# Block-diagonal gate products of a recurrence: channels reordered so that each 128-channel tile holds one whole block and a third of a shared one

**Trace summary.** How to read it: one execution, slowest core, us unless ns; L and a number is a source line. 1 busy time by engine, 2 the same in 40 slices (tenths; PEclk the granted TensorE clock), 3 DMA queues, 4 the chain that set the end, 5 groups by cost and what they waited for, 6 DMA issues and landing times.

```text
span 2436.2 us, 31659 instructions
## 1 busy us (share of the span) xinstructions
PE 2383.6 (98%) x10925; PEld 1937.0 (80%) x10925; DVE 1946.9 (80%) x1727; ACT 1351.0 (55%) x1273; POOL 724.4 (30%) x402
## 2 busy tenths in 40 slices
PE   8999999999999999999979999999999999999998
PEld 7677788777777887887867888888888888888887
DVE  7687568576875696797369999999999999999995
ACT  4342232334422325434447877778777777777783
POOL 5333352233333532243322222222222222222210
PEclk9999999999999998999989999999999999999998
DMA  6232146222321482331249999999999999999993
GB/s 237 93 113 87 61 130 224 66 70 89 118 82 61 165 336 69 82 110 53 89 144 383 381 378 374 384 374 378 377 377 374 381 375 376 377 377 381 372 374 126
DMA packets 105324, 572.41 MB, mean 235 GB/s; under 512 B 14921, under 2 KB 15081, under 8 KB 55402
## 3 DMA queue, kind: packets, MB, share of 16 engines
q1 hardware_dynamic: 87530, 513.46, 56.1%
q0 software_dynamic: 17424, 57.73, 8.4%
q10 hardware_dynamic: 288, 0.14, 0.0%
HBM read 558.68 MB, written 25.70 MB: 240 GB/s over the span
## 4 chain that ended last, share of the span: by engine, by line
PE 88%; DVE 7%; DVEq 2%; issue 1%; ACT 1%; DMA 1%; ACTq 0%; POOL 0%; POOLq 0%
PE ps L1727 85%; PE ps L1300 2%; DVE scr L2588 1%; DVE scr L2428 1%; DVEq L2590 1%; DMA scr<-in_ada 1%; DVE y_split L2365 1%; PE ps L698 0%; DVE mix L2479 0%; DVE scr L2477 0%; DVE w_split L1464 0%; DVEq L2375 0%; DVE hT L2625 0%; PE ps L767 0%; DVE scr L1009 0%
## 5 line engine op out<-in xcount | busy, mean ns | idle before, releaser
L1464 DVE TENSOR_TENSOR w_split<-raw,w_split 128x2048 fp32r<-128x2048 f32 x384 | 873.7, 2290 | 93.9 <-ACT w_split L1392 83.3
L1727 PE MATMUL ps<-y_split,pieces_split 128*128 128x512 f32 x3600 | 846.2, 395 | 15.9 <-POOLq L2795 7.4
L1392 ACT ACTIVATE w_split<-raw 128x2048 fp32r<-128x2048 f32 x384 | 735.3, 1915 | 161.7 <-PE ps L1727 158.4
L1727 PEld LDWEIGHTS ps<-y_split,pieces_split 128*128 128x128 f32 x3600 | 680.2, 189 | 168.1 <-issue 26.1
L1727 PE MATMUL ps<-w_split,rows_T 128*128 128x512 f32 x3072 | 730.0, 392 | 1.0 <-DVE rows_T L1470 1.0
L1727 PEld LDWEIGHTS ps<-w_split,rows_T 128*128 128x128 f32 x3072 | 575.8, 188 | 120.2 <-DVE rows_T L1470 1.5
L2783 POOL TENSOR_TENSOR pieces_split<-pieces,pieces_split 128x1024 fp32r<-128x1024 f32 x151 | 372.1, 2475 | 649.7 <-ACT pieces_split L2061 519.9
L2061 ACT ACTIVATE pieces_split<-pieces 128x1024 fp32r<-128x1024 f32 x144 | 151.4, 1058 | 427.2 <-PE ps L1727 395.9
L1727 PE MATMUL ps<-w_split,hidden_T 128*128 128x512 f32 x1536 | 358.8, 389 | 1.4 <-DVE hidden_T L1470 1.4
L1727 PEld LDWEIGHTS ps<-w_split,hidden_T 128*128 128x128 f32 x1536 | 288.2, 188 | 61.4 <-DVE hidden_T L1470 1.6
L1552 POOL DMA_INDIRECT acc_rows<-rows,lst x32 | 63.7, 1991 | 318.3 <-ACT rows L1411 318.3
(11 more groups left out here) (299 smaller groups left out, 2040.7 us busy)
## 6 DMA issues: line engine op xcount, KB each, us to landing
raw<-in_w_moe SPq DMA_DIRECT2D x384, 1024.0 KB, 7.2
pieces<-in_pieces SPq DMA_DIRECT2D x181, 512.0 KB, 3.6
scr<-in_ada POOLq DMA_DIRECT2D x48, 512.0 KB, 5.6
scr<-in_ple SPq DMA_DIRECT2D x2, 1536.0 KB, 7.0
acc_rows<-in_zeros POOLq DMA_DIRECT2D x5, 512.0 KB, 10.9
h_rows<-shift_row SPq DMA_DIRECT2D x1, 2052.0 KB
hT<-in_xT SPq DMA_DIRECT2D x8, 256.0 KB, 5.4
h_rows<-scr POOLq DMA_DIRECT2D x4, 512.0 KB, 9.9
```

The costliest lines, as they stand in the source:

```text
L1392: nc.scalar.activation(wsp[:, (p - earlier) % SPLIT, 0], raw[:, p % RAW if raw_at is None else raw_at, :], ACT.Copy).then_inc(high, 3 if p ...
L1464: nc.vector.tensor_tensor(wsp[:, at_, 1], raw[:, p % RAW if raw_at is None else raw_at, :], wsp[:, at_, 0].bitcast(F32), ALU.subtract).the ...
L1727: return pe.matmul(out, lhsT, rhs, start=start, stop=stop)
```

**Timings so far.**

| what | value |
|---|---|
| time, median of 3 runs | 2437.36 us (2436.85 to 2438.86) |
| span of the profiled execution | 2436.2 us |
| TensorE matmul (PE) busy | 2383.6 us, 98% |
| VectorE (DVE) busy | 1946.9 us, 80% |
| ScalarE (ACT) busy | 1351.0 us, 55% |
| GpSimd (POOL) busy | 724.4 us, 30% |
| the chain that ended last | PE 88%, DVE 7%, DVEq 2%, issue 1%, ACT 1%, DMA 1% |

**Computes.**

```python
y = rms_norm(h, mix_norm[i])
proj = y @ w_in[i]
x_lru, g_lru, q, k, v, g_ret, u_sgu, v_sgu, g_sgu = jnp.split(proj, split_points, axis=-1)
lru_out = rg_lru(causal_depthwise_conv(x_lru, lru_conv_w[i], lru_conv_b[i]),
                 lru_w_a[i], lru_b_a[i], lru_w_x[i], lru_b_x[i], lru_lambda[i])
...
mixed = jnp.concatenate([lru_out * jax.nn.silu(g_lru),
                         ret_out * jax.nn.silu(g_ret),
                         sgu_out * jax.nn.silu(g_sgu)], axis=-1)
h = h + mixed @ w_out[i]
```

**Change tried.** The channels of the recurrence are permuted on the host, in every weight and parameter that has them. In a group, tile t now holds block t whole (96 channels) and, on partitions 32t to 32t+31, a third of the group's fourth block. So one product for each tile and gate covers blocks 0 to 2. The fourth block's input is packed by ScalarE, with three copies of 32 partitions, into a tile of 96 rows; one product per gate makes its output, whose 128 columns are used in three thirds. ScalarE takes the tanh of those thirds from two new banks in the A ring (`rs`, `is`, behind r, i of the three tiles), onto the same 32 partitions that the tile's first tanh had filled; it frees both banks after the last. The signal to VectorE that a tile's gates are there is now given after that second part.

```diff
@@ -88,7 +88,7 @@
     out = col(a, "xl0", "xl1", "xl2") + col(v, "gl0") + col(a, "xl3", "xl4", "xl5") + \
         col(v, *(f"gl{i}" for i in range(1, 6)))
     for g, count in ((0, 4), (1, 2)):
-        out += [(f"lru{g}.{w}", False, a, f"i{3 * g + 2}") for w in range(2)]
+        out += [(f"lru{g}.{w}", False, a, f"is{g}") for w in range(2)]
         out += partial(f"v{g}", count, f"v{g}.{ST - 1}")
         out += col(v, *(f"gr{i}" for i in (range(2) if g == 0 else range(2, 6))))
     for h in range(HEADS):
@@ -216,14 +216,21 @@
 PRODUCTS = ((0, 0), (0, 1), (1, 0))
 
 
-def lru_pairs():
-
-    return [(k, m) for m in range(3) for k in range(3)
-            if any(max(k * P, b * LRU_BLOCK) < min((k + 1) * P, (b + 1) * LRU_BLOCK)
-                   and max(m * P, b * LRU_BLOCK) < min((m + 1) * P, (b + 1) * LRU_BLOCK) for b in range(4))]
-
-
-PAIRS = lru_pairs()
+LRU_SHARE = LRU_BLOCK // 3
+
+
+def lru_places():
+
+    out = []
+    for g in range(2):
+        for t in range(3):
+            own = [(4 * g + t) * LRU_BLOCK + i for i in range(LRU_BLOCK)]
+            shared = [(4 * g + 3) * LRU_BLOCK + t * LRU_SHARE + i for i in range(LRU_SHARE)]
+            out += own[:t * LRU_SHARE] + shared + own[t * LRU_SHARE:]
+    return np.array(out)
+
+
+LRU_PLACE = lru_places()
 
 
 def build(nc, io):
@@ -349,6 +356,7 @@
         late_sq = decay.rearrange("p a b -> p (a b)")[:, 2 * S:].rearrange("p (k c n) -> p k c n", k=2, c=2)
         csum, croot = xl[:, 0, 4:4 + CTX], xl[:, 1, 4:4 + CTX]
         vs = vnat[:, :, 0:S]
+        shared_in = [vnat[:, 2 * g:2 * g + 2, S:S + S // 2] for g in range(2)]
 
 
         at = [0]
@@ -403,7 +411,7 @@
         a_order += [f"xl{i}" for i in range(6)]
         v_order += [f"gl{i}" for i in range(6)]
         for g in range(2):
-            a_order += [f"{w}{3 * g + m}" for m in range(3) for w in ("r", "i")]
+            a_order += [f"{w}{3 * g + m}" for m in range(3) for w in ("r", "i")] + [f"rs{g}", f"is{g}"]
             a_order += ["rt"] if g == 0 else []
             a_order += [f"v{g}.{t}" for t in range(ST)]
         v_order += [f"gr{i}" for i in range(6)]
@@ -461,6 +469,7 @@
         y_ready = sem("y_ready")
         pool_turns = sem("pool_turns")
         xc_ready = sem("xc_ready")
+        shared_ready = sem("shared_block_ready")
         th_ready = sem("th_ready")
         ri_ready = sem("ri_ready")
         la_ready = sem("la_ready")
@@ -1841,16 +1850,18 @@
 
                 for g in range(2):
                     pe.wait_ge(xc_ready, layer * 6 + 3 * g + 3)
-                    wbd = [direct(f"lru{g}.{wi}")[:, 0:7 * P].rearrange("p (n m) -> p n m", n=7) for wi in range(2)]
+                    wbd = [direct(f"lru{g}.{wi}")[:, 0:4 * P].rearrange("p (n m) -> p n m", n=4) for wi in range(2)]
                     for m in range(3):
-                        ks = [(n, k) for n, (k, mm_) in enumerate(PAIRS) if mm_ == m]
                         for wi, wn in enumerate(("r", "i")):
                             name = f"{wn}{3 * g + m}"
                             pe.wait_ge(A.free, A.reusable(layer, name))
-                            for j, (n, k) in enumerate(ks):
-                                x = mm(ps[:, A.bank(name), :], wbd[wi][:, n, :], xc[:, 3 * g + k, :],
-                                       j == 0, j == len(ks) - 1)
-                            x.then_inc(A.full, 1)
+                            mm(ps[:, A.bank(name), :], wbd[wi][:, m, :], xc[:, 3 * g + m, :], True,
+                               True).then_inc(A.full, 1)
+                    pe.wait_ge(shared_ready, layer * 2 + g + 1)
+                    for wi, name in enumerate((f"rs{g}", f"is{g}")):
+                        pe.wait_ge(A.free, A.reusable(layer, name))
+                        mm(ps[:, A.bank(name), :], wbd[wi][0:LRU_BLOCK, 3, :], shared_in[g][0:LRU_BLOCK], True,
+                           True).then_inc(A.full, 1)
                     if g == 0:
                         turned_root()
                     natural(lambda t: f"v{g}.{t}", f"v{g}", *((4, 512) if g == 0 else (2, 256)))
@@ -2085,11 +2096,23 @@
                 gate("gl0", 0, 0)
                 for i in range(3, 6):
                     ahead(f"xl{i}")
+
+                def shared_rows(g):
+                    for t in range(3):
+                        act.wait_ge(xc_ready, layer * 6 + 3 * g + t + 1)
+                        part = slice(t * LRU_SHARE, (t + 1) * LRU_SHARE)
+                        nc.scalar.activation(shared_in[g][part], xc[part, 3 * g + t, :].rearrange(
+                            "p (a b) -> p a b", a=2), ACT.Copy)
+                    act.drain().then_inc(shared_ready, 1)
+
+                shared_rows(0)
                 if layer == 0:
                     prep_log()
 
                 for i in range(1, 6):
                     ahead(f"gl{min(i, 4)}")
+                    if i == 1:
+                        shared_rows(1)
                     gate(f"gl{i}", i, i)
 
                 for g in range(2):
@@ -2101,7 +2124,15 @@
                                              bias=par_all[:, layer, PC["b_a"] + i:PC["b_a"] + i + 1]).then_inc(A.free, 1)
                         nc.scalar.activation(tmp[:, m, :], full(A, f"i{i}"), ACT.Tanh, scale=0.5,
                                              bias=par_all[:, layer, PC["b_x"] + i:PC["b_x"] + i + 1]).then_inc(A.free, 1)
+                    act.drain()
+                    for m in range(3):
+                        i, part = 3 * g + m, slice(m * LRU_SHARE, (m + 1) * LRU_SHARE)
+                        nc.scalar.activation(mix[part, 9 + m, :], full(A, f"rs{g}")[part], ACT.Tanh, scale=0.5,
+                                             bias=par_all[part, layer, PC["b_a"] + i:PC["b_a"] + i + 1])
+                        nc.scalar.activation(tmp[part, m, :], full(A, f"is{g}")[part], ACT.Tanh, scale=0.5,
+                                             bias=par_all[part, layer, PC["b_x"] + i:PC["b_x"] + i + 1])
                         act.drain().then_inc(ri_ready, 1)
+                    act.sem_inc(A.free, 2)
                     if g == 0:
                         nc.scalar.activation(rT, full(A, "rt")[:, 0:8], ACT.Copy)
                         act.drain().then_inc(A.free, 1)
@@ -2465,7 +2496,7 @@
                         dve.drain()
                         nc.vector.scalar_tensor_tensor(t, t, -2.0, d, ALU.mult, ALU.mult).then_inc(ratio_ready, 1)
                         dve.drain()
-                    dve.wait_ge(A.full, A.done(layer, f"i{3 * g + 2}"))
+                    dve.wait_ge(A.full, A.done(layer, f"is{g}"))
                     for m in range(3):
                         i = 3 * g + m
                         x, a, uu = xc[:, i, :], mix[:, 6 + m, :], mix[:, 9 + m, :]
@@ -2887,32 +2918,31 @@
         w = X["w_in"][l]
         sizes = np.cumsum([0, 768, 768, 768, 768, 768, 768, 512, 512, 512])
         xl, gl, q, k, v, gr, u, vs, gs = (w[:, a:b] for a, b in zip(sizes[:-1], sizes[1:]))
+        xl, gl = xl[:, LRU_PLACE], gl[:, LRU_PLACE]
         col = {**{f"xl{i}": (xl, i) for i in range(6)}, **{f"gl{i}": (gl, i) for i in range(6)},
                **{f"gr{i}": (gr, i) for i in range(6)}, **{f"q{i}": (q, i) for i in range(6)},
                **{f"k{i}": (k, i) for i in range(6)}, **{f"gs{i}": (gs, i) for i in range(4)},
                **{f"u{i}": (u, i) for i in range(4)}, **{f"g{i}": (X["w_ple_gate"][l], i) for i in range(DK)}}
-        wbd = np.zeros((2, 2, len(PAIRS), P, P), np.float32)
+        wbd = np.zeros((2, 2, 4, P, P), np.float32)
         for wi, name in enumerate(("lru_w_a", "lru_w_x")):
             for g in range(2):
-                for n, (kt, mt) in enumerate(PAIRS):
-                    for b in range(4):
-                        r0, r1 = max(kt * P, b * 96), min((kt + 1) * P, (b + 1) * 96)
-                        c0, c1 = max(mt * P, b * 96), min((mt + 1) * P, (b + 1) * 96)
-                        if r0 < r1 and c0 < c1:
-                            wbd[wi, g, n, r0 - kt * P:r1 - kt * P, c0 - mt * P:c1 - mt * P] = \
-                                X[name][l, 4 * g + b, r0 - b * 96:r1 - b * 96, c0 - b * 96:c1 - b * 96]
+                for t in range(3):
+                    at = np.delete(np.arange(P), np.arange(t * LRU_SHARE, (t + 1) * LRU_SHARE))
+                    wbd[wi, g, t][np.ix_(at, at)] = X[name][l, 4 * g + t]
+                wbd[wi, g, 3, 0:LRU_BLOCK, 0:LRU_BLOCK] = X[name][l, 4 * g + 3]
         by_name = {n: piece(m[:, i * P:(i + 1) * P], DK) for n, (m, i) in col.items()}
         for g in range(2):
             for wi in range(2):
                 lru = wbd[wi, g].transpose(1, 0, 2).reshape(P, -1)
                 by_name[f"lru{g}.{wi}"] = np.pad(lru, ((0, 0), (0, PIECE - lru.shape[1])))
+        w_out = np.concatenate([X["w_out"][l][0:768][LRU_PLACE], X["w_out"][l][768:]])
         for i in range(4):
             by_name[f"v0.{i}"] = piece(v[2 * i * P:(2 * i + 2) * P, 0:512], 2)
```

(7 more changed lines are left out.)

**Outcome.** Run time stayed within half a per cent, up by 0.22%.

The changed kernel takes 2442.54 us (median of 11 runs, 2440.66 to 2447.39) against 2436.91 us of the kernel before (11 runs, 2436.35 to 2438.86): a ratio of 1.0022, with a 95% interval of 1.0014 to 1.0029. It is slower by 5.6 us, and the time lies above the range that was given. The profiled execution took 2447.39 us, the longest of the eleven; its span of 2445.6 us is 9.4 us longer than the span before.

What follows compares the result with a forecast made beforehand. TensorE was taken to bound the kernel, with a VectorE and ScalarE stretch between each layer's gate groups. About 1.2 us kept per layer, 2 to 3 over two, gave 2435.2 us, range 2429 to 2441.

Steps and rivals of the forecast that it cites:

- the sum: Forecast's total of removed products, added tanhs and new waits: about 1.2 us kept per layer, 2 to 3 us over two.
- Removed: 24 products of 0.87 us, 20.9 us: Gate products of both layers: 24 of 56 go, at 0.87 us each, taking 20.9 us of TensorE time away.
- First group: TensorE waits about 2.2 us for the shared banks and keeps 3 of 5.2 us: First group: products end at 7.0 us instead of 12.2; second value tile waits for shared banks until 10.5; some 3 us kept.
- the 3 us that were forecast: First group's gain, said to be all that moves the release of the second group's first bank earlier.
- Second group: TensorE arrives 5.2 us early at a bank that is freed only after VectorE's recurrence: Second group, third tile: four products ahead instead of ten bring TensorE 5.2 us sooner to a first bank ScalarE frees.
- Behind it stand four products as before: Second group, after the first bank's release: four gate products remain, the same number as in the kernel before.
- Then 1.5 us of waiting at the value tiles: Second group: two value tiles take 2.0 us, shared banks are free after 3.5 us, so 1.5 us of new waiting.
- A layer keeps 1.2 us: Net gain claimed per layer, about 1.2 us; 2 to 3 us over two layers, hardly more than the times' spread.
- The two terms that were given: First group's 3 us earlier release, and the second group's 1.5 us of new waiting at the value tiles.
- The way to a slower kernel: Shared tanhs and semaphore steps taking 2 us more in each of four groups: about 2443 us; chance of slower 0.13.
- the waits that they cause: Shared banks come free only after all three tanh pairs: TensorE waits about 2.2 us in first group, 1.5 in second.

**Why the prediction was wrong.**

The prediction was 2435.2 us, between 2429 and 2441, with 0.13 for slower. The kernel takes 2442.54 us and is slower by 5.6 us.

**The main cause.** Most of the time of the 24 products that the change removes became waits of TensorE, and in or just behind the two longer waits of each layer TensorE's clock fell to half, so that the work which follows took longer than before. In the profiled execution four gate products took 6.68 us at a clock of 0.50 (1.2 GHz) behind a wait of 5.29 us, where four at 1.00 (2.4 GHz) take 3.6 us; 92 value products behind a wait of 2.11 us took 22.75 us, where with that wait filled they took 21.15 us. Against the full clock that is 3.1 and 1.6 us in layer 0, and 2.5 and 1.4 us in layer 1: 8.6 us that no term of the sum had. With products added that only fill those two waits, 14 us of useless work, the clock stayed at 1.00 and the kernel took 2434.84 us, ratio 0.9991 (0.9982 to 1.0000), where the change as made has 1.0022 (1.0014 to 1.0029). The Trainium skill's page "TensorE: Matmul & The Clock Gate", section "HAM oscillation — how this bites in real kernels", describes this pattern: a wait between bursts of products, after which each burst starts at the half clock. The trace agrees for the long wait: 5.29 us without a product, and the four products behind it began at a granted clock of 0.50. Behind the 2.11 us wait of layer 0 it differs a little: the products began at 1.00, and the clock fell within the next microsecond.

Point by point:

- *Removed: 24 products of 0.87 us, 20.9 us.* Right: sixteen records took 7.03 us, 0.88 us a product.
- *First group: TensorE waits about 2.2 us for the shared banks and keeps 3 of 5.2 us.* The wait was right: 2.11 us. **The gain was not kept**: the slow clock behind the wait took 1.6 and 1.4 us of it, and the forecast had no term for that. With both waits filled, the release in the second group came 2.8 us earlier than before (51.6 us after the first gate product instead of 54.4 us, in layer 1), which is the 3 us that were forecast.
- *Second group: TensorE arrives 5.2 us early at a bank that is freed only after VectorE's recurrence.* Right: 5.29 and 5.57 us.
- *"Behind it stand four products as before."* **This step failed.** Four products they were, but at the half clock: 6.68 and 6.13 us instead of 3.6. The sum took every duration from rows at the full clock and used it behind waits that the kernel before didn't have.
- *Then 1.5 us of waiting at the value tiles.* Measured: 1.66 and 1.67 us.
- *A layer keeps 1.2 us.* The two terms that were given make 1.5 us (3 us less 1.5 us). With both waits filled a layer kept 0.8 us (68.5 for 69.3 us and 68.8 for 69.6 us). So the sum of work and waits held to 0.7 us a layer or better; what it lacked was the clock.
- *The way to a slower kernel was put down to the shared tanhs taking 2 us more in each group, 2443 us.* The time came out there, by luck and not by that way: a pair of these tanhs took 1.35 us, less than the 1.38 us in the sum.

How the profiled 9.4 us come about: the two stretches with the gates are 3.8 and 3.0 us longer, 6.8 us together. For layer 0: 12 products less are -10.4 us; waits of 2.11, 5.29 and 1.66 us against 0.1 us before are +9.0; the slow clock is +4.7; together 3.3 of 3.8 us. The remaining half microsecond probably lies where a run of products is broken off, since the last of each run is seen for longer than the step to the next (four value products took 1.20 us where four steps are 0.92). The other 2.6 us of the profiled span lie outside the stretches, 0.25 us ahead of the first and the rest behind the second. There both kernels have the same work and clock falls of their own, and the same products took a different time in each execution, either way: 64 small ones 10.99 us before and 9.17 us after (mean granted clock 0.63 and 0.77), 24 others 5.74 us before and 8.33 us after (1.00 and 0.66). So these 2.6 us are not put down to the change; the profiled execution was the longest of eleven, and the median is 5.6 us up and not 9.4.

The tanhs of the shared thirds are the other cost, and the forecast had the waits that they cause. With them left out the kernel took 2434.24 us, ratio 0.9981 (0.9972 to 0.9991), and the stretches were 67.0 and 67.2 us; but the long wait (5.28 us) and the four slow products behind it (6.55 us) were still there.

**What to carry to other kernels.**

Before counting removed products as time, follow TensorE to the next wait behind them: where a bank is released by another engine's chain, as here by a tanh behind VectorE's recurrence, the products ahead of the release are free, and taking them away only makes a gap. Then price the gap twice, as idle time and as the slower clock of the work behind it; here a gap of over 5 us cost 2.3 to 3.1 us more, and one of 2 us cost 1.4 to 2.8 us. Here a result that was read in three small pieces held its bank until the last piece, and a small piece cost as much as a whole one (a tanh on 32 partitions took 0.68 us, on 128 partitions 0.69 us).

**What the runs showed of the hardware.**

- More work made the kernel faster: with twelve repeated products in the long wait the ratio to the kernel before was 1.0000 instead of 1.0022, and with sixteen small ones in the short wait as well 0.9991 (0.9982 to 1.0000, against 1.0014 to 1.0029 for the change as made).
- Around a wait of only 2.11 us the clock fell, in all four instances profiled here (in layer 0 of the changed kernel it was 0.79 over the next 8.3 us). In layer 0 it fell after the products had started again, and the wait itself was all at 1.00; in layer 1 it fell inside the wait (mean 0.90 in the changed kernel, 0.82 with the long wait filled). The wait of 1.66 us in the second group left it at 1.00 in all eight instances. The work around these two waits differs, so they give no limit.
- The price of one and the same wait changes from one instance to the next. The 92 value products behind 2.11 us took 22.75, 22.55, 22.76 and 23.99 us in four instances, the four gate products behind 5.3 to 5.6 us took 6.68, 6.55, 6.43, 6.42, 6.13 and 5.85 us in six. For these six the moment of the fall orders the price: the mean clock over the wait was 0.93, 0.90, 0.88, 0.88, 0.83 and 0.77, so the earlier the clock fell inside the wait, the less of it was left for the products. The page "TensorE: Matmul & The Clock Gate" of the Trainium skill, section "Part 1: The HAM clock gate", says that the gate judges activity on a clock of its own, which does not start with the kernel's work; the spread fits that, but no run here shows when it judges.
- A wide spread of times is no mark of such a wait by itself: the eleven times of the changed kernel lie within 6.7 us and those of the kernel before beside them within 2.5 us, but 33 later runs of the kernel before lie within 8.6 us.
